# Squares added in pairs, three tiles side by side, and W_out's load, the masks and FFN 2's input in another order

**Profile.** The page is one execution under the profiler, slowest core; times in us unless marked ns, Lnnn a source line. Parts: engine busy times, 40 slices in busy tenths (PEclk is TensorE's granted clock), DMA queues, the critical chain, the costliest instruction groups (busy, mean ns, idle before and its releaser), DMA issues.

```text
span 1044.0 us, 12956 instructions; the slowest of 8 cores (1038.6 to 1044.0 us)
## 1 busy us (share of the span) xinstructions
PE 1024.8 (98%) x4872; PEld 848.8 (81%) x4872; DVE 733.1 (70%) x1119; ACT 428.1 (41%) x689; POOL 6.3 (1%) x26
## 2 busy tenths in 40 slices
PE   8999999999999999999999999999999999899997
PEld 6888888888888888888888888887898877878886
DVE  5996766758586666757576676799543646599996
ACT  6763223231322323231322323464233455488885
POOL 1000000000000000000000000000000000000000
PEclk9999999999999999999999999999999999999999
DMA  8112111111111112111111211700573133599992
GB/s 252 53 41 81 43 58 61 41 62 40 61 61 41 61 41 81 40 43 61 57 45 56 66 41 57 246 1 4 163 220 125 40 86 116 194 319 330 325 336 93
DMA packets 32509, 108.15 MB, mean 104 GB/s; under 512 B 3592, under 2 KB 4416, under 8 KB 32192
## 3 DMA queue, kind: packets, MB, share of 16 engines
q1 hardware_dynamic: 32208, 107.23, 31.7%
q10 hardware_dynamic: 144, 0.05, 0.0%
q0 software_dynamic: 96, 0.05, 0.0%
HBM read 106.79 MB, written 0.52 MB: 103 GB/s over the span
## 4 chain that ended last, share of the span: by engine, by line
PE 86%; DVE 6%; DMA 4%; ACT 2%; issue 1%; SPq 0%; DVEq 0%; ACTq 0%
PE PS L879 36%; PE PS L901 23%; PE PS L2422 7%; PE PS L1705 6%; PE PS L2393 2%; PE PS L2371 2%; DMA w_more<-in_weights 2%; DMA w_raw<-in_weights 1%; PE PS L849 1%; DMA x_first<-in_xt 1%; PE PS L2449 1%; PE PS L1851 1%; PE PS L1686 1%; DVE wb L539 1%; PE PS L1650 1%
## 5 line engine op out<-in xcount | busy, mean ns | idle before, releaser
L879 PE MATMUL PS<-x_op,r_hi 128*128 128x512 f32 x1120 | 344.8, 389 | 0.0
L879 PEld LDWEIGHTS PS<-x_op,r_hi 128*128 128x128 f32 x1120 | 210.2, 188 | 43.7
L879 PE MATMUL PS<-x_op,r_lo 128*128 128x512 f32 x560 | 217.8, 389 | 0.0
L901 PE MATMUL PS<-h_hi,r_hi 128*128 128x512 f32 x352 | 137.5, 391 | 0.0
L901 PE MATMUL PS<-h_lo,r_hi 128*128 128x512 f32 x352 | 137.0, 389 | 0.0
L901 PE MATMUL PS<-h_hi,r_lo 128*128 128x512 f32 x352 | 137.0, 389 | 0.0
L1007 DVE TENSOR_TENSOR fT<-fT,PS 128x512 f32<-128x512 f32 x160 | 106.0, 684 | 36.3 <-PE PS L901 36.3
L879 PEld LDWEIGHTS PS<-x_op,r_lo 128*128 128x128 f32 x560 | 105.1, 188 | 21.8
L579 ACT ACTIVATE r_hi<-w_raw 128x512 fp32r<-128x512 f32 x108 | 67.0, 623 | 102.7 <-PE PS L901 87.5
L579 ACT ACTIVATE r_hi<-s_raw 128x512 fp32r<-128x512 f32 x80 | 49.3, 627 | 91.4 <-DVE s_raw L634 33.5
L901 PEld LDWEIGHTS PS<-h_hi,r_hi 128*128 128x128 f32 x352 | 66.1, 188 | 14.0 <-DVE fT L1007 0.4
(11 more groups left out here) (355 smaller groups left out, 1592.5 us busy)
## 6 DMA issues: line engine op xcount, KB each, us to landing
w_raw<-in_weights SPq DMA_DIRECT2D x112, 512.0 KB, 4.2
w_more<-in_weights SPq DMA_DIRECT2D x60, 512.0 KB, 10.5
xT<-in_xt SPq DMA_DIRECT2D x2, 2048.0 KB, 14.0
x_first<-in_xt SPq DMA_DIRECT2D x7, 512.0 KB, 13.7
w_a<-in_cmp_w SPq DMA_DIRECT2D x4, 512.0 KB, 6.0
w_b<-in_cmp_w SPq DMA_DIRECT2D x4, 512.0 KB, 5.4
early_gains<-in_early_gains SPq DMA_DIRECT2D x1, 1536.0 KB, 11.1
late_gains<-in_late_gains SPq DMA_DIRECT2D x1, 1024.0 KB, 11.6
```

The lines of the kernel that those rows point to most:

```text
L879: mm = pe_.matmul(PS[:, bank, :], a, b, start=(OPENS[i] and j == 0 and s == 0), stop=(j == PAIRED - 1 and s == 2), skip_group_check=True)
L901: mm = pe_.matmul(PS[:, ring[r % 4], :], a, b, start=(c == 0 and s == 0), stop=(c == 1 and s == 2))
```

**Timings so far.**

| | us |
|---|---|
| time, median of 3 (lowest, highest) | 1047.43 (1045.51, 1048.89) |
| the profiled execution's own time | 1045.87 |
| its span on the slowest core (all cores: 1038.6 to 1044.0) | 1044.0 |
| TensorE busy | 1024.8 (98%) |
| VectorE busy | 733.1 (70%) |
| ScalarE busy | 428.1 (41%) |
| share of TensorE in the chain that ended last | 86% |
| TensorE's wait for the added squares of norm 4 (L700, for L693) | 0.6 |
| second half's two tiles side by side, from and to | 719.0 to 731.4 |
| scores, transposes and values, from and to | 856.4 to 910.4 |

**Task.**

```python
def _rmsnorm(x, g):
    return x * lax.rsqrt(jnp.mean(x * x, axis=-1, keepdims=True) + EPS) * g

f = _swiglu(_rmsnorm(h, ffn1_pre_g), ffn1_w_gate, ffn1_w_up, ffn1_w_down)
h = h + 0.5 * _rmsnorm(f, ffn1_post_g)
u = _rmsnorm(h, mix_pre_g)
proj = u @ w_in                    # q, keys and values of two mixers, gates
...                                # o_nsa: softmax over masked scores of three branches; o_gla
mix = jnp.concatenate([o_nsa, o_gla], axis=-1) @ w_out
h = h + _rmsnorm(mix, mix_post_g)
f = _swiglu(_rmsnorm(h, ffn2_pre_g), ffn2_w_gate, ffn2_w_up, ffn2_w_down)
h = h + 0.5 * _rmsnorm(f, ffn2_post_g)
...                                # a gated embedding is added last
```

**Change tried.** The squares of norms 3, 4 and 5 are added two chunks at a time (one operation over 2 x 512 columns), and one last operation joins the pair. In the second half three tiles (ks, kw, gk0) share each chunk instead of two, and VectorE empties the bank of the third tile of the first half together with the first two, one chunk sooner than before. The load of W_out's sixth unit is issued ahead of four loads of FFN 2. In each item of scores the mask matmuls follow all fp32r matmuls. FFN 2's input is made as (h + scaled mix) * gain, where before h * gain and gain * gain were made early in the attention and joined with the mix; the residual is no longer a separate step behind it.

```diff
--- before.py
+++ after.py
@@ -156,7 +156,7 @@
 BOTH = ["ks", "kw", "gk0", "gk1", "kc", "vc"]
 V_TILES = [(n, h) for h in range(2) for n in BOTH] + [(n, 0) for n in ("gq", "q")] + [("h", 0), ("h", 1)] + \
           [("tok", 0), ("tok", 1), ("qT", 0), ("gqT", 0)] + [("tok", t) for t in range(2, NT)] + [("gv", t) for t in range(NT)] + [("gog", 0)]
-SIDE_BY_SIDE, LATER_TOGETHER = 4, 2
+SIDE_BY_SIDE, LATER_TOGETHER = 4, 3
 V_AT = {x: v for v, x in enumerate(V_TILES)}
 V_BANKS = [v % 6 for v in range(V_AT["gv", 0])] + [t % 3 for t in range(NT)] + [2]
 GD_BANKS, GPRE_BANKS, CMP_BANK = (3, 4), (5, 3, 4, 5), 6
@@ -643,7 +643,8 @@
 
     PARTS = {k: [range(0, 3), range(3, 6), range(6, 8)] if k == 2 else [range(0, 4), range(4, 8)] if k == 3 else [range(KC)] for k in NORM_ORDER}
     ADDED = [(k, c) for c in range(1, KC) for k in (1, 0)] + \
-            [(k, c) for k in NORM_ORDER[2:] for part in PARTS[k] for c in part[1:]]
+            [(2, c) for part in PARTS[2] for c in part[1:]] + \
+            [(k, c) for k in (3, 4, 5) for part in PARTS[k] for c in [f"to {x}" for x in part[2::2]] + [part[-1]]]
 
     def squared(k, c):
 
@@ -691,6 +692,19 @@
         if c > part[1]:
             dve.wait_ge(*added(k, c - 1))
         dve.tensor_tensor(squares(k, part[0]), squares(k, part[0]), squares(k, c), ALU.add).then_inc(sq_summed, 1)
+
+    def dve_add_pairs(dve, k, part):
+
+        buf, h = (sq_buf if k == 3 else fT), k % 2
+        pair = lambda c: buf[:, c:c + 2, h * HALF:(h + 1) * HALF]
+        for c in part[2::2]:
+            dve.wait_ge(*squared(k, c + 1))
+            if c > part[2]:
+                dve.wait_ge(*added(k, f"to {c - 2}"))
+            dve.tensor_tensor(pair(part[0]), pair(part[0]), pair(c), ALU.add).then_inc(sq_summed, 1)
+        dve.wait_ge(*added(k, f"to {part[-2]}"))
+        first = squares(k, part[0])
+        dve.tensor_tensor(first, first, squares(k, part[1]), ALU.add).then_inc(sq_summed, 1)
 
     def pe_sum_up(pe_, k, which=None):
 
@@ -1242,11 +1256,12 @@
         sp.wait_ge(own_exp, 2)
         sp.dma_start(p_raw[:, :, :], A["pt"]).then_inc(p_loaded, 16)
         sp_load(sp, U_OUT + 4)
+        sp_load(sp, U_OUT + 5)
 
         sp.wait_ge(go_done, 1)
         for u in range(RAW_MORE + RAWS, RAW_MORE + RAWS + 4):
             sp_load(sp, u)
-        for u in range(U_OUT + 5, RAW_MORE + RAWS):
+        for u in range(U_OUT + 6, RAW_MORE + RAWS):
             sp_load(sp, u)
 
         sp.wait_ge(s_ready, len(ITEMS) - 1)
@@ -1523,14 +1538,6 @@
                 dve.wait_ge(masks_made, 13)
                 dve.tensor_tensor(at_sb[:, :].rearrange("p (h n) -> p h n", h=HEADS), PS[:, 4, :].rearrange("p (h n) -> p h n", h=HEADS),
                                   gla_causal[:, :].unsqueeze(1).to_broadcast([P, HEADS, P]), ALU.mult).then_inc(a_masked, 1)
-            if it == 2:
-                dve.wait_ge(gains_loaded, 16)
-                dve.wait_ge(qz_ready, 5)
-                dve.wait_ge(v_act, owner_rank(V_AT["h", 0]))
-                dve.wait_ge(v_dve, owner_rank(V_AT["h", 1]))
-                dve.tensor_tensor(u_tok[:, :], h_tok[:, :], early_gains[:, 2, :], ALU.mult).then_inc(gains_joined, 1)
-                dve.wait_ge(gains_joined, 1)
-                dve.tensor_tensor(early_gains[:, 2, :], early_gains[:, 1, :], early_gains[:, 2, :], ALU.mult).then_inc(gains_joined, 1)
             if 4 <= it < 8:
                 dve_rest(dve, U_OUT + 1 + it - 4)
             for n in TURN_AFTER.get(it, ()):
@@ -1562,21 +1569,21 @@
 
         for u in range(U_OUT + SLOTS + 2, U_OUT + KC + SLOTS - 2):
             dve_rest(dve, u)
-
-        dve.wait_ge(gains_joined, 2)
-        gained(sig, early_gains[:, 2, :], 0, 1)
+        dve.wait_ge(gains_loaded, 16)
+        gained(t_tok, early_gains[:, 1, :], 0, 1)
         join_squares(MIX_NORM, 2)
-        gained(sig, early_gains[:, 2, :], 1, 2)
+        gained(t_tok, early_gains[:, 1, :], 1, 2)
         scale = tok_reciprocal(MIX_NORM)
+        dve.wait_ge(v_act, owner_rank(V_AT["h", 0]))
+        dve.wait_ge(v_dve, owner_rank(V_AT["h", 1]))
         dve.wait_ge(tok_scaled, 2)
         for b in range(2):
             cols = slice(b * HALF, (b + 1) * HALF)
-            dve.scalar_tensor_tensor(u_tok[:, cols], sig[:, cols], scale, u_tok[:, cols], ALU.mult, ALU.add).then_inc(u_tok_ready, 1)
-        for b in range(2):
-            gained(t_tok, early_gains[:, 1, :], b, 2)
+            dve.scalar_tensor_tensor(h_tok[:, cols], t_tok[:, cols], scale, h_tok[:, cols], ALU.mult, ALU.add).then_inc(tok_h, 1)
+            dve.wait_ge(tok_h, b + 1)
+            dve.tensor_tensor(u_tok[:, cols], h_tok[:, cols], early_gains[:, 2, :][:, cols], ALU.mult).then_inc(u_tok_ready, 1)
         for i in range(2, 6):
             lo_set(i)
-        residual(scale, 4)
         for u in range(U_OUT + KC + SLOTS - 2, U_OUT + KC + SLOTS):
             dve_rest(dve, u)
         tok_reciprocal(PRE_NORM)
@@ -1603,7 +1610,7 @@
         gained(t_tok, late_gains[:, 0, :], 0, 4)
         join_squares(FFN2_NORM, 5)
         gained(t_tok, late_gains[:, 0, :], 1, 5)
-        residual(tok_reciprocal(FFN2_NORM), 6)
+        residual(tok_reciprocal(FFN2_NORM), 4)
         for i in range(6, 10):
             lo_set(i)
         for u in range(U_GATE + SLOTS - 2, U_END):
@@ -1623,7 +1630,7 @@
             dve.tensor_tensor(t_tok[:, cols], u_tok[:, cols], late_gains[:, 1, cols], ALU.mult).then_inc(tok_scaled, 1)
             if x == 1:
                 join_squares(PLE_NORM, 5 + x + 1, x)
-        residual(tok_reciprocal(PLE_NORM), 6 + len(GATE_PARTS))
+        residual(tok_reciprocal(PLE_NORM), 4 + len(GATE_PARTS))
 
     def pe_late(pe_):
         def scores(it):
@@ -1642,20 +1649,19 @@
                                     skip_group_check=True)
             else:
                 keys, t0, w = ((ks_hi, ks_lo), 0, SEQ) if b == SLC else ((kw_hi, kw_lo), WT0, WINW)
-                for c0 in range(0, w, HALF):
-                    c1 = min(w, c0 + HALF)
-                    n = (c1 - c0) // P
-                    first = t0 + c0 // P
+                parts = [(c0, min(w, c0 + HALF)) for c0 in range(0, w, HALF)]
+                for c0, c1 in parts:
                     for s, (a, k) in enumerate(passes([x[:, hd * P:(hd + 1) * P] for x in (q_hi, q_lo)], [x[:, c0:c1] for x in keys])):
                         pe_.matmul(to[:, c0:c1], a, k, start=(s == 0), stop=(s == 2))
 
-                    mm = pe_.matmul(to[:, c0:c1].rearrange("p (a b) -> p a b", a=n), neg_tileb[:, :],
-                                    identb[0:NT, first:first + n].unsqueeze(2).to_broadcast([NT, n, P]), start=False, stop=True,
-                                    skip_group_check=True)
-                    if b == WIN and c0 == 0:
-                        mm = pe_.matmul(to[:, 0:P], identb[:, :], neg_past[:, :], start=False, stop=True, skip_group_check=True)
-                    if c1 == w:
-                        mm = pe_.matmul(to[:, w - P:w], identb[:, :], neg_future[:, :], start=False, stop=True, skip_group_check=True)
+                for c0, c1 in parts:
+                    n, first = (c1 - c0) // P, t0 + c0 // P
+                    pe_.matmul(to[:, c0:c1].rearrange("p (a b) -> p a b", a=n), neg_tileb[:, :],
+                               identb[0:NT, first:first + n].unsqueeze(2).to_broadcast([NT, n, P]), start=False, stop=True,
+                               skip_group_check=True)
+                if b == WIN:
+                    pe_.matmul(to[:, 0:P], identb[:, :], neg_past[:, :], start=False, stop=True, skip_group_check=True)
+                mm = pe_.matmul(to[:, w - P:w], identb[:, :], neg_future[:, :], start=False, stop=True, skip_group_check=True)
             mm.then_inc(s_ready, 1)
 
         def turn(n):
@@ -2205,26 +2211,24 @@
             dve_input(dve, 0, KC - 1)
             dve_rest(dve, UNIT_OF["kc"])
             for part in PARTS[3]:
-                for c in part[1:]:
-                    dve_add(dve, 3, c)
+                dve_add_pairs(dve, 3, part)
             dve_rest(dve, UNIT_OF["vc"])
             dve_norm(dve, 3)
             for part in PARTS[4]:
-                for c in part[1:]:
-                    dve_add(dve, 4, c)
+                dve_add_pairs(dve, 4, part)
             for c in range(KC):
                 dve_residual(dve, 3, c)
                 if c == 1:
                     dve_norm(dve, 4)
                 if c > 0:
                     dve_input(dve, 1, c - 1)
-                for v in {3: (0, 1), 4: (2,), 5: (3,)}.get(c, ()):
+                for v in {3: (0, 1, 2), 5: (3,)}.get(c, ()):
                     empty_tile(dve, "dve", v)
             dve_input(dve, 1, KC - 1)
             for part in PARTS[5]:
-                for c in part[1:]:
-                    dve_add(dve, 5, c)
+                dve_add_pairs(dve, 5, part)
             cmp_bias = vec[:, VEC_AT["cmp_k_pe"]:VEC_AT["cmp_k_pe"] + 2 * CMP_BLOCK].rearrange("p (n c) -> p n c", n=2)
+            dve.wait_ge(*added(5, KC - 1))
```

**After the run.** Change in run time: -0.57%.

| | before | after |
|---|---|---|
| time, median of 20 (lowest, highest of those compared), us | 1047.41 (1045.51, 1050.87) | 1044.41 of all 20; 1035.94 to 1050.26 in the 14 compared |
| ratio, 95% interval | | 0.9943 [0.9922, 0.9965] |
| the profiled execution's own time, us | 1045.87 | 1049.13 |
| its spans over the eight cores, us | 1038.6 to 1044.0 | 1032.9 to 1037.4 on six, 1047.2 on two |
| VectorE busy on the slowest core, us | 733.1 | 730.3 |

The account below looks back on a forecast made before the run. TensorE was taken to set the end, busy 1024.8 of 1044.0 us, so only its waits and its own stream count. Savings of 2.5 + 2.0 + 1.2 + 0.3 = 6.0 us took 1047.4 to 1041.4, between 1038.5 and 1045.0.

Parts of the forecast that it names:

- All four terms: Savings forecast: W_out load order 2.5 us, grouped masks 2.0, norms' waits 1.2, FFN 2's input 0.3; sum 6.0 us.
- the W_out load: Attention: loaded ahead of four FFN 2 loads, it lands some 4 us sooner, ending most of TensorE's 3.0 us wait; 2.5 us.
- The masks: Scores: one change between fp32r and bf16 and back goes in each of eight items, 0.2 to 0.3 us each, about 2.0.
- The norms and the three tiles: Second half: paired adds and three tiles end waits of 0.8 us for u_lo and 0.6 for norm 4's sum; 1.2 counted.
- FFN 2's input: Before FFN 2: u_tok's second half ready about 1.3 us later, but a 0.6 us wait for weights goes; 0.3 us counted.
- The way to the other side: FFN 2: loads held 4 us run late, costing 4 us plus 2 for u_tok; time 1047.4, or 1049.9 without the load's gain.

**Why the prediction was right, and where it was not.**

The forecast was 1041.4 us, 6.0 below before, faster with chance 0.82. The direction and the mechanisms held, and the recorded ratio of 0.9943 is 6.0 us too; but that match is luck. It averages executions with full clock, 1035.9 to 1039.7 us with a median of 1037.8, with four of 14 at 1049.1 to 1050.3. At full clock the median of 1037.8 lies just below the range of the forecast, 1038.5 to 1045.0: the change was worth 8.9 us (ratio 0.9915, six later executions; 8.3 to 9.6 in the other sets), and over half of it, 4.8 us, is the order of one load. All four terms together were too small, the load's above all, and something that the prediction hadn't at all, two cores at a clock of 0.81 through FFN 2, took part of it back.

**The main cause, the W_out load: right in its mechanism, mis-sized.** The prediction said that a unit of W_out was loaded behind four loads of FFN 2, that ScalarE waited 4.38 us for it and TensorE 3.0 for ScalarE, and took 2.5 us for ending that. Moving this one load ahead in the kernel before gave 4.8 us of the 8.9 (1042.73 us, ratio 0.9955 [0.9941, 0.9968]), and with it put back in the changed kernel the ratio was 0.9961, where the changed kernel has 0.9915. Of that second difference up to 4 us can be a lower clock at the start of FFN 1, which three of its profiled cores had; its stretch from the first value matmul to W_out's first, 22.2 us on all cores with the change and up to 26.7 with the load put back, is the load's own. What was left out stood in the profile of before: on the slowest core, the 3.0 us wait was followed by some 3 us at a granted clock of 0.50. The stretch from the first value matmul to W_out's first was 27.2 us there, and is 22.4 with the load moved alone: 4.8 us, of which 3.0 is the wait and most of the other 1.8 the half clock (16 matmuls that start every 0.21 us instead of 0.11). The wait also differs by core, from 0.6 to 3.6 us, and the clock fell only on the two cores with 3.0 and 3.6. A time that is the slowest core's takes in the largest of these, unless another core is as late by something else; the median core won only 24.3 - 22.4 = 1.9 us, and the longest span of the two profiled executions fell by 2.3 (1044.0 to 1041.7).

**The masks: about right.** The forecast was 2.0 us for taking one change between fp32r and bf16 and back out of eight items, 0.25 each. The two starts it named give 0.33 + 0.32 - 2 x 0.23 = 0.19; the trace has a third, 0.33 us to the second fp32r matmul behind a mask, and the items themselves became 0.30 us shorter (selected) and 0.25 (window), 2.2 in all. TensorE's scores went from 28.3 to 26.7 us on every core, the rest of the attention from 22.4 to 22.2: 1.8 us. With the masks put back alone the scores are at 28.3 again, so nothing on VectorE or ScalarE hid most of the cost; where the other 0.4 went wasn't followed. That the type is what costs isn't shown: these masks also use 8 rows where the scores use 128.

**The norms and the three tiles: right, too small.** The forecast took the waits for the squares (0.6) and for `u_lo` (0.8) and counted 1.2 us. On the lowest core of each kernel this stretch went from 172.5 to 170.3 us, 2.2 in all. With two tiles side by side again and the pairs kept it was 171.6: 0.9 us for a listed wait of 0.6, and 1.3 to 1.4 for a listed 0.8 (by the cores' medians 1.1 and 0.9). The time with two tiles, 1039.43 us, was no different from that with three. So the sum of the listed waits was the wrong price, half as much again was gained on the lowest cores. Part of the rest shows in the rows: behind a wait for `u_lo` the first matmul took 0.50 us where it takes 0.39 in a stream, and the next started 0.34 us later where it is 0.23. Where all of it lies wasn't tried.

**FFN 2's input: right in sign, too small.** The forecast was 0.3 us: a second half of `u_tok` 1.3 us later, against the 0.6 us wait for weights behind the residual. The trace has both: the second half is ready 1.9 us behind W_out's end where it was 0.5 on the same core, which gives 0.5 us of new wait for `u_tok`, and the 0.6 is gone. What the sum left out is the waits for the low parts, down from 1.0 to 0.4. The stretch from W_out's end to the last stage went from 101.3 to 100.6 us, 0.7. This part wasn't undone by itself.

**The way to the other side came in small.** It was that FFN 2's loads, held up 4 us, would run late and cost 4 us. With the load moved alone, W_out took 14.5 us as before, and FFN 2 a median of 102.2 us over the cores where before had 101.3 and the changed kernel 100.6. TensorE waited there up to 1.4 us for the low part `h_lo` on five cores, in before on one: some 0.9 us was paid in the median, and the time fell by 4.8 all the same.

**What the prediction had nothing on: a clock of 0.81.** The clock fell on cores 2 and 3 of the profiled execution at about 921 us, with TensorE busy before, and made FFN 2's stretch 113.2 us instead of 100.6. Four executions took some 12 us more with such a pair (1049.1 to 1050.3, to a median of 1037.8), and a fifth took 1051.5; five more of the 20 had larger falls, up to 1192.5 us. By their times, none of 20 of the kernel before had either (1050.9 at most). The Trainium skill, "TensorE: Matmul & The Clock Gate", Part 1, has a peak-current limiter that takes a whole die to 13/16 of the clock, 0.8125, once three of its cores run dense matmuls. The level agrees with the 0.81 here. The extent doesn't: cores 0 and 1 of the same die stayed at full clock while 2 and 3 fell. Nor does the condition: all eight cores run matmuls through the whole kernel, TensorE 98% busy in the profile of before, with mean clocks of 0.996 to 0.999. The measurement decides. That the change brings this on, with a TensorE that no longer rests in the attention, is plausible and not shown: in 12 further executions of the changed kernel, on two chips, the small fall of one pair didn't come again, nor in five of the kernel before with the load moved, where TensorE no longer rests there either. Larger falls, with times above 1110 us, came on those two chips with both kernels, in 4 of 23 executions of the kernel before and 2 of 12 of the changed one. This stays open.

**What to carry to other kernels.**

Where a queue is shared, put the load that the next rounding waits for ahead of those that only fill spare slots, even if its own slot is still busy: 4.8 us came from the order of one load, and up to 1.4 us of new waits further on. Price a wait of the matrix engine with the clock behind it, and on each core; the time is the slowest core's, and a wait that varies by core hides more than the median shows. Group matmuls of one kind: each change from fp32r over 128 rows to bf16 over 8 rows and back cost 0.2 to 0.3 us in a stream that nothing else limited. And look at what a mean is made of before it is compared with a forecast: here it was 10 executions at 1038 us and four at 1050.

**What the hardware showed that was not expected.**

- TensorE idle for 3.0 and 3.6 us in the attention was followed by about 3 us at a granted clock of 0.50, on those two cores; waits of 0.6 to 2.2 us on the six others were not. With the load put back, a wait of 2.6 us was, and in the changed kernel run again one of 1.0 us in the projections, with TensorE busy before and behind.
- At the start of FFN 1 the clock was 0.50 for 3 or 7 us on 9 of the 48 profiled cores in the six profiles of the changed kernel and its three variants, on none of 16 of the kernel before and the one with the load moved. Core 7 of the changed kernel, the slowest of the six at full clock in FFN 2 (1037.4 us), is one. Nothing in the change touches that stretch; the cause is open.
- A granted clock of 0.81 on two of the four cores of a die with their neighbours at full clock, from 921 us to the end. In the four other executions that show it the cores come in pairs too: 0 and 1 with 6 and 7, 0 and 1, 6 and 7, 4 and 5.
- Within bf16, a mask matmul over 128 rows started 0.31 us behind one of 512 columns over 8 rows, where a second one over 8 rows started 0.23 us behind it.
- VectorE adds 2 x 512 columns that lie 4 KB apart in 1.22 us, against 0.69 for 512. In a chain of adds that wait for each other, one starts every 0.77 us with 512 columns and every 1.30 us with 2 x 512: 0.24 us less for each pair.
